# The shift of the first layer as a 129th column of the sample products, with the order around it and the state stores changed

### What is the reference?

```python
def rmsnorm(x, g):
    xf = x.astype(jnp.float32)
    y = xf * lax.rsqrt(jnp.mean(xf * xf, axis=-1, keepdims=True) + EPS)
    return (y * g.astype(jnp.float32)).astype(x.dtype)

def trunk(x, c, start_pos, pool_prev, sconv_prev, ffn_prev, ...):
    for l in range(DEPTH):                                        # DEPTH = 2
        mod = jax.nn.silu(c) @ w_ada[l] + b_ada[l]                # (B, 6D)
        sh1, sc1, g1, sh2, sc2, g2 = [m[:, None, :] for m in jnp.split(mod, N_MOD, axis=-1)]
        h = rmsnorm(x, norm_mix[l]) * (1 + sc1) + sh1
        if l % 2 == 0:
            proj = h @ w_in0[e]                                   # (B, L, 2048)
            a, xin, bg, cg = jnp.split(proj, [512, 1024, 1536], axis=-1)
            ya, npool = pool_mixer(a, pool_prev[e], start_pos, w_pool[e], s_pool[e])
            yc, nconv = causal_dwconv(cg * xin, sconv_prev[e], sconv_w[e], sconv_b[e])
            mix = jnp.concatenate([ya, bg * yc], axis=-1) @ w_out0[e]
            # new_pool, new_sconv: the last 15 and the last 2 input rows of each sequence
        else:
            ...   # gelu(h @ w_uv1), spatial gating in chunks of 128, w_out1
        x = x + g1 * mix
        h = rmsnorm(x, norm_ffn[l]) * (1 + sc2) + sh2
        up, nffn = causal_dwconv(h @ ffn_up[l], ffn_prev[l], ffn_conv_w[l], ffn_conv_b[l])
        ga, va = jnp.split(up, 2, axis=-1)
        x = x + g2 * ((jax.nn.gelu(ga) * va) @ ffn_down[l])
    return rmsnorm(x, norm_final), ...
# pool_mixer: per group g of 128 channels a trailing mean over 2, 4, 8 or 16 rows (15 rows of
# carried state ahead), minus the row itself, times w_pool[g], times s_pool
# causal_dwconv: y = b + sum_k w[k] * ext[:, k:k+L], width 3, two rows of carried state ahead
```

### What was edited?

It has five parts, all in stage `m0A` or at its edges.

1. `ha` is widened by two columns. Column 1152 takes the shift in bf16, so that the sample product of a block has 129 columns and its last one is the bias; the groups of one-column products go from twelve to four (the four pooling blocks, in one bank).
2. The order around it: TensorE does the whole block `("x", s, 1)` and `pool_map(s, 2)` before it waits for the shift, and the products of the pooling blocks' bias come last, behind the samples. VectorE makes the shift and the samples' `h` before `pool_diff(s, 3)` and no longer between its steps. ScalarE takes the biases of the blocks x0, x1 and b0 one by one, and `conv_init` of later blocks is behind the eviction of the samples of `b`.
3. Half of the squares of the second 512 columns (k of 4 to 7) move from ScalarE to VectorE, the sums are computed in two feed steps, and the steps that apply the norm come one feed step earlier.
4. Three idle products of 128 columns in float32 stand before the transpose of `m0A`.
5. The short conv's sample state goes from `E` into the `hist` tile by a GpSimd copy, and one store of 32 columns follows where four stores of 160 columns were. The four stores of the pooling state become one. The waits on those stores become waits on the copies. The small tiles `rc` and `fix` move into the `cffn` tile, into space that is free then.

```diff
@@ -28,6 +28,7 @@
 HELD = {(0, 4): (NS_W, 1), (0, 5): (NS_W + 1, 1), (0, 6): (NS_W + 2, 1), (0, 7): (NS_W + 3, 1), (0, 3): (NS_W, 2)}
 FLUSH_ADA = {"m0B": ((10,), (11,), (12,), (13,))}
 GATE_AT = {1: 8, 3: 9}
+SUMS_IN_TWO = ('m0A',)
 STAGES = ("m0A", "m0B", "f0A", "f0B", "m1A", "m1B", "f1A", "f1B")
 FFN = ("f0A", "f0B", "f1A", "f1B")
 
...
@@ -42,8 +43,8 @@
 
 
 SQ_AT = (0, 1, 4, 4, 5, 5, 5, 6)
-CH_AT = (7, 8, 9, 10, 10)
-AP_AT = (11, 11, 12, 12, 13, 13, 14, 14, 14, 15)
+CH_AT = (7, 8, 9, 10, 10, 10)
+AP_AT = (10, 10, 11, 11, 12, 12, 13, 13, 13, 14)
 
 
 def norm_at(squares, chain, products, last=()):
...
@@ -73,6 +74,9 @@
 ADA_AT = {"m0B": pieces(0, 14, (0, 2, 4, 6, 8, 9)),
           "f0A": pieces(0, 20, (1, 2, 4, 6)) + pieces(1, 0, (5, 6, 7, 8, 10, 13, 17, 21, 22, 23, 29, 40)),
           "f0B": pieces(1, 12, (2, 4, 9, 16, 21, 23, 32, 40)), "m1A": pieces(1, 20, (0, 9, 21, 28))}
+
+
+IDLE_AT_TRANS = {'m0A': 3}
 
 
 def feed_table(s):
...
@@ -820,6 +820,10 @@
             for _ in range(n):
                 spread(out[:, 0:128], 0)
 
+        def idle_products(out, n):
+            for _ in range(n):
+                gemm(out[:, 0:128], [(id_t[:, :], id_t[:, :])])
+
         def spread_rows(out, c):
 
             return gemm(out, [(sel_t[:, c:c + 1].to_broadcast([32, 128]), rt_t[:, :])])
...
@@ -835,6 +839,21 @@
                 last = gemm(out[:, mm * 17:mm * 17 + 17], [(wap(slot, k, mm), sc_t[:, k, :]) for k in range(8)])
             last.then_inc(full, 1)
 
+        def sums_rest(s, st, out, full):
+            if s in SQ_DVE:
+                e.wait_ge(sqd_made, 8 * SI[s] + 16)
+                if st == 0:
+                    e.wait_ge(sq_made, SQ0[s] + 9)
+            elif s == "m0A":
+                e.wait_ge(sq_made, SQ0[s] + 12)
+                e.wait_ge(sqh_made, 4)
+            else:
+                e.wait_ge(sq_made, SQ0[s] + (17 if st == 0 else 16))
+            last = sums(out, st, 1)
+            if st == 0:
+                last = sums(out, st, 2)
+            last.then_inc(full, 1)
+
         def feed(s, f):
             steps, pieces = f.next()
             st = NST[s]
...
@@ -842,19 +861,14 @@
                 if x == "sums":
                     out, full = single(("sums", s))
                     e.wait_ge(sq_made, SQ0[s] + (14 if s == "m0B" else 8))
-                    last = sums(out, st, 0)
-                    if s in SQ_DVE:
-                        e.wait_ge(sqd_made, 8 * SI[s] + 16)
-                        if st == 0:
-                            e.wait_ge(sq_made, SQ0[s] + 9)
-                    else:
-                        e.wait_ge(sq_made, SQ0[s] + (17 if st == 0 else 16))
-                    last = sums(out, st, 1)
-                    if st == 0:
-                        last = sums(out, st, 2)
-                    last.then_inc(full, 1)
+                    sums(out, st, 0)
+                    if s not in SUMS_IN_TWO:
+                        sums_rest(s, st, out, full)
+                elif x == "sums1":
+                    sums_rest(s, st, bank_of(("sums", s))[0], ps_full[pl.ps[("sums", s)] % 2])
                 elif x == "trans":
                     out, full = single(("trans", s))
+                    idle_products(out, IDLE_AT_TRANS.get(s, 0))
                     e.wait_ge(spl_made, 4 * NI[s] + 4)
                     e.wait_ge(sel_made, 4)
                     gemm(out[0:32, 0:128], [(spl_t[:, :], idb_t[:, :])]).then_inc(full, 1)
...
@@ -924,7 +938,7 @@
             last.then_inc(full, 1)
 
         def bias_terms(out, slot, half):
-            return gemm(out, [(wap(slot, k, half), shb_ap[:, k:k + 1]) for k in range(8)])
+            return gemm(out, [(wap(slot, k, half), ha_t[:, k, 1152:1153]) for k in range(8)])
 
         def mixer0a(s):
             f = Feed(s)
...
@@ -937,7 +951,7 @@
 
             def samp(key, slot, half):
                 out, full = single(key)
-                h_samp(out, slot, half).then_inc(full, 1)
+                gemm(out[:, 0:129], [(wap(slot, k, half), ha_t[:, k, 1024:1153]) for k in range(8)]).then_inc(full, 1)
 
             main(("P", s, 3), slots[1], 1)
             e.wait_ge(wp_in, 16)
...
@@ -958,32 +972,28 @@
             main(("c", s, 0), slots[2], 1)
             ada(0, 2)
             ada(0, 3)
-            pp, full = pair(("x", s, 1))
-            h_half(0, slots[3], 1, pp, 0)
-            out, one = single(("bias", 0))
+            main(("x", s, 1), slots[3], 1)
+            pool_map(s, 2, wp_ap)
             e.wait_ge(shb_made, 1)
-            for j in range(8):
-                last = bias_terms(out[:, j:j + 1], slots[j // 2], j % 2)
-            last.then_inc(one, 1)
-            h_half(0, slots[3], 1, pp, 1).then_inc(full, 1)
             e.wait_ge(hs_made, 1)
             samp(("x", s, 0), slots[2], 0)
             samp(("c", s, 0), slots[2], 1)
+            samp(("x", s, 1), slots[3], 1)
             out, full = single(("PS", s))
             for g in range(4):
                 last = h_samp(out, slots[g // 2], g % 2, g * 128)
             last.then_inc(full, 1)
             samp(("b", s, 0), slots[3], 0)
-            samp(("x", s, 1), slots[3], 1)
-            pool_map(s, 2, wp_ap)
+            out, one = single(("bias", 0))
+            for j in range(4):
+                last = bias_terms(out[:, j:j + 1], slots[j // 2], j % 2)
+            last.then_inc(one, 1)
             for n in range(1, 9):
                 i, w, nm = 1 + n // 3, n % 3, "xcb"[n % 3]
                 b, half = conv_at(i, w)
                 if half == 0:
                     slots[b] = piece(("in0", s, b))
-                out, one = single((nm, s, i))
-                h_samp(out, slots[b], half)
-                bias_terms(out[:, 128:129], slots[b], half).then_inc(one, 1)
+                samp((nm, s, i), slots[b], half)
                 pp, full = pair((nm, s, i))
                 h_half(0, slots[b], half, pp, 0)
                 feed(s, f)
...
@@ -1335,17 +1345,6 @@
             evict(bgs[0][:, 0:1024], ("b", s, 0))
             evict_samp(rst(2), ("bcast", "open"), flat=True)
             map_out(s, 1)
-            e.wait_ge(*bank_read(("bias", 0)))
-            e.wait_ge(*freed(("x", s, 0)))
-            act(bgs[1][:, 0:1024], bgs[1][:, 0:1024], AF.Identity, bias=bias(4)).then_inc(xfix_made, 1)
-            evict_samp(bgs[1][:, 1024:1152], ("x", s, 0), flat=True)
-            e.wait_ge(d_made, 3)
-            e.wait_ge(cp_made, 3)
-            evict(E[2][:, 0:1024], ("x", s, 1), AF.Identity, bias=bias(7))
-            bank, free = bank_of(("PS", s))
-            e.wait_ge(*full_of("ps", ("PS", s)))
-            act(ext4[:, :, :, 15:23], bank[:, :].rearrange("p (g b s) -> p g b s", g=4, s=8), AF.Copy).then_inc(free, 1)
-            evict_samp(bgs[0][:, 1024:1152], ("b", s, 0), flat=True)
             own_ab = [0]
 
             def bias_out(key, j):
...
@@ -1354,9 +1353,24 @@
                 act(bias(j), bank[:, 128:129], AF.Copy).then_inc(ab_made, 1)
                 own_ab[0] += 1
 
+            bias_out(("x", s, 0), 4)
+            evict_samp(bgs[1][:, 1024:1152], ("x", s, 0), flat=True)
+            e.wait_ge(*freed(("x", s, 0)))
+            e.wait_ge(ab_made, own_ab[0])
+            act(bgs[1][:, 0:1024], bgs[1][:, 0:1024], AF.Identity, bias=bias(4)).then_inc(xfix_made, 1)
+            e.wait_ge(d_made, 3)
+            e.wait_ge(cp_made, 3)
+            bias_out(("x", s, 1), 7)
+            evict_samp(E[2][:, 1024:1152], ("x", s, 1), flat=True)
+            e.wait_ge(ab_made, own_ab[0])
+            evict(E[2][:, 0:1024], ("x", s, 1), AF.Identity, bias=bias(7))
+            map_out(s, 2)
+            bank, free = bank_of(("PS", s))
+            e.wait_ge(*full_of("ps", ("PS", s)))
+            act(ext4[:, :, :, 15:23], bank[:, :].rearrange("p (g b s) -> p g b s", g=4, s=8), AF.Copy).then_inc(free, 1)
+            bias_out(("b", s, 0), 6)
+            evict_samp(bgs[0][:, 1024:1152], ("b", s, 0), flat=True)
             conv_init(s, 0)
-            evict_samp(E[2][:, 1024:1152], ("x", s, 1), flat=True)
-            map_out(s, 2)
             for n in range(1, 9):
                 i, nm = 1 + n // 3, "xcb"[n % 3]
                 if nm == "x":
...
@@ -1373,7 +1387,6 @@
                     feed(s, f)
                     if i == 1:
                         map_out(s, 3)
-                    conv_init(s, i)
                 else:
                     feed(s, f)
                     if i == 1:
...
@@ -1383,6 +1396,7 @@
                         e.wait_ge(ce_made, i - 1)
                     bias_out(("b", s, i), 6 + 3 * i)
                     evict_samp(bgs[i % 2][:, 1024:1152], ("b", s, i), flat=True)
+                    conv_init(s, i)
                     evict(bgs[i % 2][:, 0:1024], ("b", s, i))
                     feed(s, f)
                     if i == 1:
...
@@ -1715,7 +1728,12 @@
                     tt(o3, bgs_v, par(P_NFIN, 8).unsqueeze(2).to_broadcast([128, 8, 128]), ALU.mult).then_inc(fin_made, 1)
```

(54 more changed lines are left out.)

### Where does the old version spend its time?

How to read it: one execution, slowest core, us unless ns; L and a number is a source line. 1 busy time by engine, 2 the same in 40 slices (tenths; PEclk the granted TensorE clock), 3 DMA queues, 4 the chain that set the end, 5 groups by cost and what they waited for, 6 DMA issues and landing times.

```text
span 1464.6 us, 27454 instructions; the slowest of 8 cores (1460.0 to 1464.6 us)
## 1 busy us (share of the span) xinstructions
PE 1414.0 (97%) x9430; PEld 745.3 (51%) x9430; DVE 1053.7 (72%) x1131; ACT 789.8 (54%) x974; POOL 331.2 (23%) x781
## 2 busy tenths in 40 slices
PE   3989999999999999999999999999999999999997
PEld 2454544455555444444566656445555544444445
DVE  4757687586787877679847446657778877767997
ACT  2365355484575637466526515546647563665554
POOL 3312221132122213222213102112213121221220
PEclk9989999999999999999999999999999999999998
DMA  9985794579675545565545535354444445445733
GB/s 208 218 177 88 121 160 73 89 126 171 100 126 97 90 73 94 96 110 96 95 80 104 96 59 87 56 95 85 85 76 83 83 81 78 80 73 98 152 70 116
DMA packets 63404, 151.72 MB, mean 104 GB/s; under 512 B 13090, under 2 KB 30114, under 8 KB 62756
## 3 DMA queue, kind: packets, MB, share of 16 engines
q0 software_dynamic: 34272, 124.53, 51.5%
q1 hardware_dynamic: 28996, 25.44, 5.8%
HBM read 252.42 MB, written 17.85 MB: 185 GB/s over the span
## 4 chain that ended last, share of the span: by engine, by line
PE 83%; DVE 6%; issue 4%; ACT 4%; DMA 2%; POOL 1%; DVEq 0%; ACTq 0%; POOLq 0%; SPq 0%
PE pp L772 76%; PE ps L772 7%; DVE Y L1624 2%; ACT Y L1241 1%; DMA hb<-w_ada 1%; ACT hb L1241 1%; DMA xa<-xp 1%; ACT ha L1241 1%; DVE Y L1627 1%; ACT E L1241 1%; DVE bg L1624 1%; DVE xa L1624 0%; POOL R L2216 0%; DVE R L1627 0%; DVE xb L1624 0%
## 5 line engine op out<-in xcount | busy, mean ns | idle before, releaser
L1624 DVE SCALAR_TENSOR_TENSOR Y<-E,par_t,Y 128x1184 f32<-128x1184 f32 (+1 forms) x368 | 502.4, 1367 | 210.1 <-ACT Y L1241 156.8
L772 PE MATMUL pp<-ha,wsl 128*128 128x512 bf16 (+2 forms) x1856 | 425.4, 380 | 0.1
L772 PE MATMUL pp<-R,wsl 128*128 128x512 bf16 (+3 forms) x1968 | 422.8, 370 | 0.0
L772 PE MATMUL pp<-hb,wsl 128*128 128x512 bf16 x1792 | 397.8, 380 | 3.9 <-ACT hb L1241 2.0
L1241 ACT ACTIVATE E<-pp 128x1024 f32<-128x1024 f32 x188 | 192.0, 1022 | 290.6 <-PE pp L772 286.4
L772 PEld LDWEIGHTS pp<-R,wsl 128*128 128x128 bf16 x1968 | 188.9, 98 | 207.4 <-issue 0.6
L772 PEld LDWEIGHTS pp<-hb,wsl 128*128 128x128 bf16 x1792 | 173.5, 98 | 212.6 <-issue 9.4
L772 PEld LDWEIGHTS pp<-ha,wsl 128*128 128x128 bf16 x1856 | 176.9, 99 | 189.7 <-issue 8.4
L1241 ACT ACTIVATE Y<-E,par_t 128x1184 f32<-128x1184 f32 (+1 forms) x184 | 240.6, 1308 | 55.0 <-DVE R L1627 26.1
L2216 POOL COPY cffn<-E 128x2 f32<-128x2 f32 x176 | 86.8, 493 | 454.1 <-ACT E L1241 454.1
L1627 DVE TENSOR_TENSOR R<-Y 128x1184 bf16<-128x1184 f32 (+1 forms) x86 | 112.2, 1305 | 5.4 <-ACT Y L1241 5.3
(11 more groups left out here) (150 smaller groups left out, 980.4 us busy)
## 6 DMA issues: line engine op xcount, KB each, us to landing
wsl<-ffn_up POOLq DMA_DIRECT2D x88, 512.0 KB, 5.5
wsl<-w_ada POOLq DMA_DIRECT2D x43, 512.0 KB, 6.9
wsl<-ffn_down POOLq DMA_DIRECT2D x32, 448.0 KB, 5.1
wsl<-w_in POOLq DMA_DIRECT2D x16, 512.0 KB, 13.5
wsl<-w_out POOLq DMA_DIRECT2D x16, 512.0 KB, 5.6
wsl<-ffn_down POOLq DMA_DIRECT2D x16, 512.0 KB, 5.4
wsl<-w_uv POOLq DMA_DIRECT2D x16, 512.0 KB, 5.9
o_ffn_s<-E SPq DMA_DIRECT2D x88, 80.0 KB, 4.6
```

Of the source, the lines that this page charges most:

```text
L772: last = e.matmul(out, lhsT=l, rhs=r, start=start and i == 0, stop=stop and i == len(terms) - 1)
L1624: return e.scalar_tensor_tensor(out=out, in0=in0, scalar=scalar, in1=in1, op0=op0, op1=op1)
```

### What were the times without the change?

| | before |
|---|---|
| times | 1465.47 and 1732.97 us, median 1599.22 |
| the profiled execution's own time | 1466.19 us |
| its span on the slowest core | 1464.6 us |
| spans of the 8 cores | 1460.0 to 1464.6 us |
| granted TensorE clock, mean of the span | 0.990 to 0.993 |
| TensorE busy | 1414.0 us, 97% |
| VectorE, ScalarE, GpSimd busy | 1053.7 us (72%), 789.8 us (54%), 331.2 us (23%) |
| chain that ended last | TensorE 83%, VectorE 6%, issue 4%, ScalarE 4%, DMA 2%, GpSimd 1% |
| DMA engines busy, 0 to 60 us | 0.86 to 1.03 |

### What was expected?

The prediction took TensorE to bound the kernel, in stage m0A too. Its terms came to some 10.5 us, cut by a third to 7.5 us from 1465.5 us: 1458 us, range 1451 to 1466 us.

### Did it help?

Change in run time: +0.35%.

The changed kernel is slightly slower: a median of 1470.04 us against 1465.96 us, lowest times of 1468.70 and 1464.58 us. Some executions of each kernel were disturbed and took up to 1735 us; the ratio, 1.0035 with an interval of 1.0021 to 1.0050, leaves those out. The profiled execution took 1469.68 us and has a span of 1468.1 us on the slowest core, against 1464.6 us. (The profile before is of an execution of its own that took 1466.19 us, and not of the one of 1465.47 us listed with it.)

The account below looks back on a forecast made before the run.

Parts of the forecast that it names:

- The stores are off TensorE's path: Store changes of the edit: said not to touch TensorE's path, with no time put on them and no reason given.
- The opening: m0A from the shift wait through the first small products: net gain about 4 us, before the later one-column products and ScalarE wait.
- the wait for the shift (2.52 us): m0A's opening: this wait goes, and with it about 2.5 us lost in 5.10 us at a granted clock of 0.51.
- bank waits of about 2 us: m0A's opening: new waits, as only two single banks serve the sample products and VectorE frees one late; 2 us.
- the wait of 1.81 us: TensorE's wait on ScalarE in m0A: mostly goes, as the bank is let free before conv_init; 1.5 us gained.
- half of the first eight, and eight later ones: One-column product groups: the first 64 products, 1.84 us, half gone; eight later groups of 0.20 us go, 1.6 us.
- The sums: m0A's sums of squares: 2.35 us wait goes, 2.6 us lost to half clock behind it; 3.5 us net gain.
- the eight later bias products: Eight groups of one-column products in m0A, 0.20 us of TensorE each: all go, for 1.6 us.
- The strongest way to the other side: m0A: bank waits in the opening and late sums halve the clock again, m0B's norm comes later; 1469 us, no chance given.
- TensorE did not outrun its weights: Weights come through DMA queues full up to 100 us: one of the reasons for taking a third off the gain.
- The wait of about 2 us at the start of `m0B`: Start of m0B: this wait stays, one of the reasons for taking a third off the gain.
- a third taken off 10.5 us: Whole sum: some 10.5 us cut for full weight queues, m0B's wait and possible half clock elsewhere, to 7.5 us.

### Why was the prediction wrong?

The prediction was 1458 us, 7.5 us faster, with a range of 1451 to 1466 us. The change made the kernel slower: 1470.04 us against 1465.96 us, a ratio of 1.0035.

**The step that failed: "The stores are off TensorE's path."** The main cause of the outcome is that the four stores of the pooling state, 184 KB each, became one of 736 KB. The first of the four had landed 8.8 us after its issue; the one store lands after 20.9 us. VectorE's `conv_end(0)`, which ends the first block of the short conv, writes over the first quarter of what the store reads. It had to wait for the whole store: 10.03 us of idle time. The change had also put four of the second half's squares behind it on VectorE, so TensorE's sums of squares waited 8.17 us where they had waited 2.35 us. With the four stores put back and nothing else, the changed kernel took 1461.24 us (ratio 0.9972 to the kernel before), against 1470.04 us (1.0035): the merge costs some 9 us. The prediction put the stores at nothing and gave no reason. The profile before shows no wait for them, but a wait that shows no idle time only says that the store had landed by then: here it had landed 0.8 us before it was needed. When its size or time changes, the question is who waits for it, what that engine does next, and for whom.

**Why the merge cost so much here.** With all squares on ScalarE and the merged store kept, the kernel took 1466.41 us; with all squares on ScalarE and four stores, 1462.97 us. So the merge costs 3.4 us without squares behind the wait, and 8.8 us with them. With the merged store alone in the kernel before it took 1466.85 us (ratio 1.0004, no difference that could be measured), although VectorE waited 10.31 us there too. That kernel had a spare idle stretch of 7.93 us on VectorE, which fell to 0.38 us; that this is what took up the cost is read from the traces and was not tested alone. The store itself was not the slower for being merged: it landed 20.9 us after its issue, and with four stores the last landed 21.5 us after the first was issued.

The Trainium skill, page "Perfetto Trace Analysis", section "DMA Optimizations", advises larger DMAs for bandwidth; it also says that splitting may allow some to start sooner, and that with generally idle DMA engines the whole may complete sooner. Here the engines were full (a share of 1.02 over the 21 us of the store) and the whole was not done sooner; the split still was worth some 9 us, since what counted was when the first quarter landed. The Trainium skill, page "DMA: Bandwidth & Descriptors", section "Why a DMA increments its semaphore by 16 and not by 1", says that only the full count means that all data landed, and that a lower one doesn't tell which bytes have. The trace agrees as far as it can: VectorE was released 21.1 us after the issue at 71.96 us, with the whole store landed at 20.9 us.

**The opening was right in kind, and its terms were those of the slowest core.** It was said that the wait for the shift (2.52 us) and the half clock behind it go, that bank waits of about 2 us appear, that one-column products go, and that later the wait of 1.81 us goes, for some 6 us up to the sums. Measured, mean of eight cores, it is 4.2 us. The wait for the shift was 1.69 us in the mean of the cores (0.26 to 2.52 us). The half clock behind it was not on every core either: with 5.10 us at a granted clock of 0.51 on the slowest core, eight products of 512 columns took 3.37 us from start to start, and on cores 1 and 7, at a clock of 1.00, they took 1.72 us. The new bank waits are 0.15, 0.76 and 0.43 us on the slowest core, and in place of the 1.81 us stand two of 0.47 and 0.35 us. A block of 129 sample columns takes 0.46 us where samples and bias took 0.65 us, close to the 0.20 us of the sum. In the code the groups of eight one-column products go from sixteen to four, which fits the two terms of the prediction (half of the first eight, and eight later ones) and not from twelve to four, as the description of the change has it.

**The sums were mis-sized, even without the merge.** 3.5 us net were put on the sums, and four of the eight later bias products lie in the same stretch for 0.8 us more. With the four stores put back, the stretch from the first sums to the next stage, `m0B`, shrank from 28.1 to 26.7 us, by 1.4 us in all. The wait of 2.35 us fell to 0.48 us, but 1.97 us of waiting appeared before the transpose: VectorE's split of the norm's root, which the transpose needs, now stands behind a `conv_end` and two taps. On the slowest core the 16 products behind it ran 4.71 us for 3.62 us, with a granted clock of 0.78 in 104.00 to 108.50 us. With the split moved ahead of that work the wait went, yet `m0B` then waited 2.83 us and its first products ran at a granted clock of 0.82; the kernel took 1460.87 us. So the norm of the second half, a chain through four engines, sets the start of `m0B` there, and products saved on TensorE in front of it come back as idle time.

**The strongest way to the other side had the right time, in part by luck.** It said 1469 us: bank waits in the opening and late sums both halve the clock, and the norm comes later. The sums and the norm were late, and the clock was 0.50 behind the sums. But the sums were late for the store, which it does not name, and the bank waits halved nothing: the granted clock was 1.00 on all cores from 62 to 90 us.

**What held.** Without the merge the change makes the kernel faster, by 4.1 us (0.9972 of 1465.96 us), about half of what was forecast. TensorE did not outrun its weights. The wait of about 2 us at the start of `m0B` was to stay: in the changed kernel it was 0.76 to 2.64 us, but with the four stores put back 0.96 us at most. A small slip in the sum changes nothing of this: a third taken off 10.5 us leaves 7.0 us, where 7.5 us was forecast.

### What carries over to other kernels?

When stores are merged, look for every wait on their semaphores, above all those that show no idle time: list what the waiting engine writes over, when the piece it needs landed before, and what is queued behind it. A merged store counts as finished when all of it has landed: on full DMA engines that was 20.9 us after the issue, where the first quarter as a store of its own took 8.8 to 10.1 us. Moving work to an idle engine puts it behind all that engine's waits, so check the waits of the new place together with the other edits of the same change.

### What did the runs show of the hardware?

The same idle time of TensorE did not always bring the same clock. After waits of 2.42 or 2.43 us at the start of `m0B` in the changed kernel, cores 3 and 7 took 8.75 us for the next 32 products, and cores 1, 2 and 4 took 7.07 us; in the kernel before, 1.94 to 2.05 us were followed by 7.07 us on all eight. With the four stores put back and the split moved earlier, 2.79 to 3.04 us were followed by 8.57 to 8.75 us on all eight. Two cores of the changed kernel:

```profile
122.72 7.07 PE L772 MATMUL pp<-hb,wsl 128*128 128x512 bf16 x32 [2.43 <-ACT hb L1251]
```

```profile
122.90 8.75 PE L772 MATMUL pp<-hb,wsl 128*128 128x512 bf16 x32 [2.43 <-ACT hb L1251]
```

The wait for the shift in the kernel before shows it too: 1.83 and 2.08 us on cores 7 and 1 were followed by a granted clock of 1.00, and eight products of 512 columns behind it took 1.72 us; after 1.75 us on core 2 they took 2.61 us, at a granted clock of 0.66.

One-column products hardly felt the lower clock. The group of 64 took 1.70 us from start to start on the slowest core of the kernel before, at a granted clock of 0.54, and 1.60 us on core 1 at 1.00; eight products of 512 columns behind it took 3.37 and 1.72 us.

After 8.17 us of idle time before the sums, the granted clock was 0.50 from 100.00 to 104.00 us and 1.00 from 105.00 us. The Trainium skill, page "TensorE: Matmul & The Clock Gate", Part 1, says that the throttled state is the default and that activity releases it; this stretch agrees, with the lower level (0.50, 1.2 GHz) first and the full one (1.00, 2.4 GHz) after TensorE had worked again.
